# The pre-norm's root moved from the rows to the matrix that TensorE turns them with

## What was changed

VectorE no longer multiplies H by the root, and no longer waits for it: H = X * gain. ScalarE writes, once for each tile of rows, a 128x128 diagonal matrix whose entries are the rows' roots (the identity, scaled by a number for each partition). TensorE turns each block of H by an ordinary float32 matmul with that diagonal as the moving operand, in place of a transpose with the identity; the tile's first turn waits for the diagonal as well as for H.

```diff
@@ -204,6 +204,7 @@
     H = sb("H", [P, 2, D], at=hsB_at)[0]
+    diag = sb("diag", [P, 2, P])[0]
@@ -271,6 +272,7 @@
+    diag_ready = sem("diag_ready")
@@ -572,6 +574,9 @@
                     square(X[:, th, half(dh)], th, 4 + dh)
                 rsqrt(n, th, 1, 1.0)
+                act.wait_ge(ident_in, 16)
+                act.wait_ge(r_ready, r_at(n, th, 1))
+                f(diag[:, th, :], ident, ACT.Copy, scale=ns[:, th, 7:8]).then_inc(diag_ready, 1)
@@ -859,13 +864,11 @@
                 bias(n, th, 1, 1.0)
-                dve.wait_ge(r_ready, r_at(n, th, 1))
                 dve.wait_ge(g2_in, 16 * n + 16)
                 if n:
                     dve.wait_ge(x_ready, x_at(n, th, 1))
                 for dh in range(2):
-                    v.scalar_tensor_tensor(H[:, th, half(dh)], X[:, th, half(dh)], ns[:, th, 7:8], G2[:, half(dh)],
-                                           ALU.mult, ALU.mult).then_inc(h_ready, 1)
+                    v.tensor_tensor(H[:, th, half(dh)], X[:, th, half(dh)], G2[:, half(dh)], ALU.mult).then_inc(h_ready, 1)
@@ -1313,9 +1316,11 @@
             for dh in range(2):
                 pe.wait_ge(h_ready, h_at(n, th, dh))
+                if dh == 0:
+                    pe.wait_ge(diag_ready, 2 * n + th + 1)
                 for x in range(4):
                     k = 4 * dh + x
-                    ins = nc.tensor.transpose(y_bank(th, dh)[:, x * P:x * P + P], H[:, th, k * P:k * P + P], ident)
+                    ins = mm(y_bank(th, dh)[:, x * P:x * P + P], H[:, th, k * P:k * P + P], diag[:, th, :], start=True, stop=True, **g32)
                 ins.then_inc(ht_ready, 1)
```

## The program it belongs to

```python
def rms_norm(x, gain):
    xf = x.astype(jnp.float32)
    y = xf * lax.rsqrt(jnp.mean(xf * xf, axis=-1, keepdims=True) + EPS)
    return (y * gain.astype(jnp.float32)).astype(x.dtype)
...
def hybrid_layer(x, ...):                # twice
    h = rms_norm(x, attn_pre_gain)
    u = h @ w_in
    ...
    x = x + rms_norm(mixed @ w_out, attn_post_gain)
    h = rms_norm(x, ffn_pre_gain)
    x = x + rms_norm(conv_ffn(h, ffn_w_up, ffn_conv_w, ffn_conv_b, ffn_w_down), ffn_post_gain)
    return x
...
    for l in range(DEPTH):               # second block, twice
        g = norm_g[l]
        f = _swiglu(_rmsnorm(x, g[0]), ffn_w_gate[l, 0], ffn_w_up[l, 0], ffn_w_down[l, 0])
        x = x + 0.5 * _rmsnorm(f, g[1])
        m = _mixer(_rmsnorm(x, g[2]), w_in[l], conv_w[l], pool_w[l], pool_scale[l], w_out[l])
        x = x + _rmsnorm(m, g[3])
        f = _swiglu(_rmsnorm(x, g[4]), ffn_w_gate[l, 1], ffn_w_up[l, 1], ffn_w_down[l, 1])
        x = x + 0.5 * _rmsnorm(f, g[5])
```

## Baseline

| | |
|---|---|
| time, median of 3 runs | 1836.22 us (1832.48 to 1836.95) |
| the profiled execution's own time | 1835.49 us |
| its span in the trace | 1833.6 us |
| PE (matmuls) busy | 1770.3 us, 97% of the span |
| DVE (VectorE) busy | 1224.4 us, 67% |
| ACT (ScalarE) busy | 1052.6 us, 57% |
| PE's share of the chain that ended last | 94% |
| mean granted TensorE clock | 0.984 of full speed |
| DVE write of one half of H (L867, 128x512) | 744 to 754 ns, 40 of them |
| ACT copy of 128x256 from a bank (L511) | 377 ns mean |

### Its profile

One profiled execution on the slowest core, in us unless ns is written; L12 is line 12 of the kernel. 1 busy time (PEld: TensorE's weight loads), 2 busy tenths in 40 slices (PEclk: granted clock), 3 DMA queues, 4 the chain that ended last, 5 costly groups with the idle time before them and its releaser, 6 DMA issues.

```text
span 1833.6 us, 26407 instructions
## 1 busy us (share of the span) xinstructions
PE 1770.3 (97%) x9874; PEld 1498.3 (82%) x9874; DVE 1224.4 (67%) x1924; ACT 1052.6 (57%) x1988; POOL 661.7 (36%) x656
## 2 busy tenths in 40 slices
PE   5989999999989999999999999999999999999998
PEld 5865888888865888888888887888888888778887
DVE  6855689975765689976665644766476657356663
ACT  5567576665477576655555556655465536565543
POOL 3114316620113326622662012566046600306640
PEclk9979999999989999999999999999999999899999
DMA  8731566665631566675766561765666575327661
GB/s 233 194 99 29 179 171 191 176 222 169 159 109 46 162 184 184 176 234 164 203 177 218 172 196 47 205 186 180 210 184 184 173 240 189 111 70 207 188 210 72
DMA packets 412224, 307.22 MB, mean 168 GB/s; under 512 B 10083, under 2 KB 366773, under 8 KB 412097
## 3 DMA queue, kind: packets, MB, share of 16 engines
q1 hardware_dynamic: 411312, 304.82, 56.5%
q0 software_dynamic: 784, 0.72, 0.2%
HBM read 304.45 MB, written 1.05 MB: 167 GB/s over the span
## 4 chain that ended last, share of the span: by engine, by line
PE 94%; ACT 3%; DVE 2%; issue 1%; DMA 1%; SPq 0%; POOL 0%; DVEq 0%; ACTq 0%
PE bank L1295 34%; PE bank L1296 17%; PE bank L1367 8%; PE bank L1368 8%; PE bank L1369 8%; PE bank L1345 3%; PE bank L1346 3%; PE bank L1335 3%; PE bank L1511 2%; PE bank L1493 1%; PE bank L1482 1%; DMA raw<-in_w_in 1%; ACT whi L511 1%; PE bank L1568 1%; ACT hsA L511 1%
## 5 line engine op out<-in xcount | busy, mean ns | idle before, releaser
L1295 PE MATMUL bank<-hsA,whi 128*128 128x512 f32 x2496 | 891.9, 402 | 2.1 <-DVE TA L823 2.1
L815 DVE TENSOR_TENSOR wlo<-raw,whi 128x1024 fp32r<-128x1024 f32 (+1 forms) x568 | 726.4, 1304 | 201.9 <-ACT whi L511 198.1
L1296 PE MATMUL bank<-hsA,wlo 128*128 128x256 f32 x2496 | 703.5, 282 | 0.0
L511 ACT ACTIVATE whi<-raw 128x1024 fp32r<-128x1024 f32 (+1 forms) x568 | 571.1, 1033 | 132.1 <-PE bank L1369 98.2
L1295 PEld LDWEIGHTS bank<-hsA,whi 128*128 128x128 f32 x2496 | 472.6, 189 | 120.0 <-DVE wlo L815 3.2
L1296 PEld LDWEIGHTS bank<-hsA,wlo 128*128 128x128 f32 x2496 | 474.8, 190 | 0.2
L511 ACT ACTIVATE low<-bank 128x256 f32<-128x256 f32 (+1 forms) x404 | 151.0, 377 | 367.9 <-PE bank L1296 330.4
L1179 POOL TENSOR_TENSOR HB<-CB,UB 128x256 f32<-128x256 f32 x88 | 123.7, 1406 | 363.7 <-ACT CB L514 363.1
L1367 PE MATMUL bank<-whi,hid 128*128 128x512 f32 x528 | 206.0, 390 | 0.0
L1369 PE MATMUL bank<-wlo,hid 128*128 128x512 f32 x528 | 205.6, 389 | 0.0
L1368 PE MATMUL bank<-whi,hid 128*128 128x512 f32 x528 | 205.4, 389 | 0.0
(11 more groups left out here) (217 smaller groups left out, 2014.2 us busy)
## 6 DMA issues: line engine op xcount, KB each, us to landing
raw<-in_ffn_w_up SPq DMA_DIRECT2D x176, 512.0 KB, 5.2
raw<-in_ffn_w_down SPq DMA_DIRECT2D x120, 512.0 KB, 4.5
raw<-in_w_in SPq DMA_DIRECT2D x104, 512.0 KB, 5.9
raw<-in_ffn_w_gate SPq DMA_DIRECT2D x88, 512.0 KB, 4.0
raw<-in_w_out SPq DMA_DIRECT2D x32, 512.0 KB, 4.5
raw<-in_ffn_w_down SPq DMA_DIRECT2D x24, 256.0 KB, 3.0
G<-in_norm_g SPq DMA_DIRECT2D x12, 512.0 KB, 7.5
raw<-in_cmp_w SPq DMA_DIRECT2D x8, 512.0 KB, 5.3
```

Source lines behind the costliest of these rows:

```text
L511: return nc.scalar.activation(out_, in_, func, **kw)
L815: v.tensor_tensor(wlo[c_ % RING][:, x:y], raw[:, c_ % RAW, x:y], whi[c_ % RING][:, x:y].bitcast(F32), ALU.subtract)\
L1295: mm(bank[b][:, 0:2 * n], whi[slot][:, at:at + P], rhs[:, 0:2 * n], start=x == 0, stop=False, **g32)
L1296: ins = mm(bank[b][:, n:2 * n], wlo[slot][:, at:at + P], rhs[:, 0:n], start=False, stop=x == len(ks) - 1, **g32)
```

## On the chip

Run time went up by 0.55%.

The changed kernel takes 1846.05 us (median of 6 runs, 1843.95 to 1847.70), beside 1836.59 us for the kernel before (6 runs). The ratio is 1.0055 with a 95% interval of 1.0042 to 1.0068: slower by about 10 us, between 7.7 and 12.5 us. The prediction had said 1849 us.

A forecast was written before the change was run, and what follows sets the result against it. The prediction took TensorE, busy for 97% of the span, to bound the kernel. Added instructions (17 us), less 4 us of waits and 0.4 us at the start, made about +12.5 us: 1849 us, range 1843 to 1862.

The forecast's parts named there:

- That the turns' own length counts, and VectorE's lighter work does not: TensorE, busy 97% of the span, runs turns in program order; making H counts only where TensorE waits for it.
- 160 more instructions at 0.10 to 0.115 us, +16 to +18 us: On TensorE, the 160 turns become two instructions each, adding 160 at 0.10 to 0.115 us: +16 to +18 us.
- The far case: On TensorE, one instruction takes 0.206 us, so the turns cost some 50 us in place of 16: about 1865 us.
- About 4 us given back behind tile 1: In TensorE's ten waits behind tile 1's turns, each wait shrinks by about 0.43 us: about -4 us in all.
- The start, -0.4 us: At kernel start, the path loses one H write (0.75 us), gains one ScalarE copy (under 0.38 us): about -0.4 us.
- The sum, +12.5 us: Over the whole kernel, 17 - 4 - 0.4 makes about +12.5 us.
- The stated way to the other side: Doubled instructions hide behind neighbours' loads, earlier H frees VectorE to split weights sooner: about 1835 us; faster given 0.03.

## Looking back

### Why the prediction was nearly right, and where it was off

The main cause of the measured 10 us (9.5 between the medians) is that an ordinary float32 matmul is two TensorE instructions where a transpose is one. The 160 turns became 320 instructions, and eight more of them took 0.91 us more of an engine that is busy for 97% of the span. With the matmul put alone into the kernel before, the ratio was 1.0055 (1.0038 to 1.0071), the same as for the whole change; with the diagonal and the lighter H, but the turns still transposes, it was 1.0004 (0.9991 to 1.0018).

- **That the turns' own length counts, and VectorE's lighter work does not: right.** H was nearly always there before TensorE came to it. Without the matmul, the earlier and lighter H changed nothing that can be measured.
- **160 more instructions at 0.10 to 0.115 us, +16 to +18 us: right, at its upper end.** A turn of a tile went from 0.79 to 1.70 us, 0.114 us for each added instruction, 18.2 us for 160, and TensorE's busy time rose by 18.5 us. The count was read from other float32 products in the trace, which stand there with twice the instructions of their source lines, and the price from 64 products that also load a new 128x128 block each time. The far case, 0.206 us for one instruction, did not come: repeating each transpose instead of changing its kind gave the same ratio, 1.0055 (1.0033 to 1.0076), so one instruction of either kind has about the same price here. The Trainium skill, "FP8 and Floating Point Precision", section "TensorE Precision Notes", says that true FP32 takes four passes through the array. The trace shows two recorded instructions for each product, each as long as one transpose instruction (283 beside 281 ns); the trace doesn't show how many passes are in one of them.
- **About 4 us given back behind tile 1: right.** The ten waits there fell from 11.7 to 7.6 us, 0.46 us at a boundary. TensorE turns the second half of a tile while ScalarE and VectorE split the first, so a longer second half fills a wait. With the matmul for tile 1 alone, five boundaries at full clock took 2.25 us more, 0.45 us each and not 0.91.
- **The start, -0.4 us: wrong.** The term was one write of H less and one small copy more on the path from the first root to the first product; that path does not set when the first product begins. From the root to the first turn it was 0.89 us (ScalarE's Ln and Exp begin at 12.37 us and end at 12.90, the turn begins at 13.82, with H written from 12.93) and is now 0.55 us (the diagonal is begun at 12.63, the turn at 13.18): the turn did move up by about 0.34 us. But ScalarE copies the turned blocks only after it has split the first weight chunk, and that waits for the chunk's DMA, until 17.21 us before and 16.85 us after. In all six traces the first product begins 4.19 to 4.20 us behind the start of that split. With the earlier H and the diagonal alone, turns still transposes, the turn began 0.33 us earlier and the first product 0.02 us; with the matmul alone, and H as late behind the root as before, the first product began 0.51 us earlier, because the DMA had landed 0.50 us earlier. Over the six traces the landing lies between 16.71 and 17.21 us. So the 0.36 us by which the changed kernel's first product is earlier are the DMA's, and that they come near 0.4 is luck. The diagonal had been put under 0.38 us by a copy twice as wide, and took 0.40 us. The Trainium skill, "ScalarE: Activation LUTs", section "What ACT_TABLE_LOAD costs", gives 186 ns plus 0.833 ns for an element, and about 93 ns for a scale that is read from memory; for 128 elements that is an estimate of 386 ns, and the 401 ns in the trace is near it.
- **The sum, +12.5 us: high by 3 us, because the part given back was counted too small.** The step that failed is that only tile 1's longer turns were given anything back, so that tile 0's were taken as paid in full. Two waits were missed. The whole first turn, 3.76 us where it was 1.94, runs while ScalarE waits for the first weight chunk and splits it, and costs nothing; the wait behind it went from 5.6 to 4.1 us. And in front of the products with tile 0 at four later boundaries TensorE had waited 0.4 us each, 1.5 us in all, for ScalarE's split of a weight chunk; the longer turn fills these waits, and with the matmul alone they are gone too. Against that, the diagonal stands ahead of a weight split in ScalarE's order, and at the start this made a new wait of 0.3 us, which both traces with the diagonal have and the others do not. In the trace, 18.5 us more busy and 7.4 us less idle make a span longer by 11.1 us. Boundary by boundary it comes to about the same, as an estimate: nine later turns of tile 0 at 0.91 us, less 1.5 us, and ten of tile 1 at 0.45 us are 11.2 us. The rest of the way to the measured 9.5 us is within the interval of 7.7 to 12.5 us.

The stated way to the other side, that the second instructions would hide behind their neighbours and the freed VectorE would bring weights sooner, failed in both halves: the added instructions are issued one behind the other at 0.114 us each, and the waits of TensorE for split weights did not shrink when the turns stayed transposes and H was changed (2.1 us beside 1.5).

### What to carry to other kernels

Before a factor is moved off one engine into a matmul that stands there anyway, count what that matmul becomes: here a float32 transpose was one instruction, the same product as an ordinary float32 matmul two, with the identity as with the diagonal, and the engine they were added to was the one that set the end. Work taken from an engine for which nobody waits was worth nothing here. That an engine's first instruction waits for a result does not put that result on the path: look at what the next consumer is held by, which here was a DMA and the order of ScalarE's program. When work is added to the bounding engine, go through each of its waits and ask whether the new work ends before the wait would: what falls into a wait is free, and here TensorE waited 7.4 us less for 18.5 us of added work.

### What the runs showed of the hardware

- The kernel's time moves with the granted TensorE clock as much as with this change. The runs of the kernel before lay between 1832.29 us, at a mean clock of 0.986, and 1841.02 us, at 0.982. The clock is below full speed in the stages where TensorE waits more: in the profiled execution of before it was 0.91 from 110 to 170 us and 0.94 from 480 to 600 us, where TensorE is busy for 92% and 94% of the time, and 1.00 from 664 to 1529 us, where it is busy for 99%. A single total can't show a difference of half a per cent; a stretch at clock 1.00 did, and two kernels with the same turns agreed there to 0.01 us (872.00 and 872.01).
- The first turn of all, after 13 us in which TensorE did nothing, took about twice the time of the others: 3.76 us for 16 instructions, beside 1.95 us later. The first 16 products behind it took 3.75 us, and the next 16 took 2.18. The clock column reads 1.00 there, so no row tells why. In this kernel the products behind the turn wait for the first weight chunk, and the turn's time is hidden.
